# The first norm of a two-block transformer kernel fed from a second layout of x, with its root applied later

**Trace summary.** How to read it: one execution, slowest core, us unless ns; L and a number is a source line. 1 busy time by engine, 2 the same in 40 slices (tenths; PEclk the granted TensorE clock), 3 DMA queues, 4 the chain that set the end, 5 groups by cost and what they waited for, 6 DMA issues and landing times.

```text
span 1058.1 us, 13403 instructions
## 1 busy us (share of the span) xinstructions
PE 1040.7 (98%) x4968; PEld 856.7 (81%) x4968; DVE 704.7 (67%) x1021; ACT 418.2 (40%) x687; POOL 550.9 (52%) x401
## 2 busy tenths in 40 slices
PE   7999999999999999999999999999999999999997
PEld 5889887777877888778888888778888888888885
DVE  5664776865498764986788887386666657671652
ACT  6223557565554143644444432442323223231222
POOL 1688895999200065244344355535465545573541
PEclk9999999999999999999999999999999999999999
DMA  6445454352445932222222113313222232223222
GB/s 257 164 168 222 138 177 161 90 165 70 180 159 212 378 131 100 81 80 80 95 83 84 54 54 150 137 43 145 95 80 79 96 142 79 80 80 127 112 80 79
DMA packets 19612, 131.93 MB, mean 125 GB/s; under 512 B 3411, under 2 KB 3811, under 8 KB 13030
## 3 DMA queue, kind: packets, MB, share of 16 engines
q1 hardware_dynamic: 8784, 92.62, 23.2%
q0 software_dynamic: 6560, 27.27, 7.9%
q10 hardware_dynamic: 4214, 11.30, 2.9%
HBM read 124.90 MB, written 6.30 MB: 124 GB/s over the span
## 4 chain that ended last, share of the span: by engine, by line
PE 95%; DVE 2%; ACT 1%; issue 0%; DMA 0%; POOL 0%; POOLq 0%; ACTq 0%; DVEq 0%
PE bank L509 81%; PE bank L500 7%; PE bank L515 3%; PE bank L756 1%; PE bank L750 1%; PE bank L908 1%; PE bank L565 1%; PE bank L745 1%; DVE arena L2193 0%; DMA small<-small_in 0%; DVE arena L2196 0%; PE bank L917 0%; PE bank L757 0%; PE bank L873 0%; ACT arena L1193 0%
## 5 line engine op out<-in xcount | busy, mean ns | idle before, releaser
L1736 POOL TENSOR_TENSOR ring_parts<-ring,ring_parts 128x1024 fp32r<-128x1024 f32 x102 | 252.3, 2480 | 257.5 <-ACT ring_parts L1193 254.6
L509 PE MATMUL bank<-hT_parts,ring_parts 128*128 128x512 f32 x1344 | 339.1, 393 | 0.8 <-ACT hT_parts L1524 0.8
L1193 ACT ACTIVATE ring_parts<-ring 128x1024 fp32r<-128x1024 f32 (+2 forms) x163 | 168.5, 1042 | 387.6 <-PE bank L509 186.4
L509 PEld LDWEIGHTS bank<-hT_parts,ring_parts 128*128 128x128 f32 x1344 | 249.6, 188 | 54.7 <-ACT hT_parts L1524 2.4
L509 PE MATMUL bank<-ring_parts,hT_parts 128*128 128x512 f32 (+1 forms) x672 | 171.5, 379 | 1.0 <-POOL ring_parts L1736 0.6
L509 PE MATMUL bank<-ring_parts,arena_parts 128*128 128x512 f32 (+1 forms) x736 | 172.4, 386 | 0.0
L509 PEld LDWEIGHTS bank<-ring_parts,arena_parts 128*128 128x128 f32 x736 | 136.6, 188 | 27.9 <-DVE arena L2431 0.3
L509 PE MATMUL bank<-arena_parts,ring_parts 128*128 128x512 f32 x592 | 148.0, 391 | 0.3 <-DVE arena_parts L2300 0.3
L509 PEld LDWEIGHTS bank<-ring_parts,hT_parts 128*128 128x128 f32 x672 | 122.4, 188 | 22.8 <-POOL ring_parts L1736 1.0
L2537 DVE SCALAR_TENSOR_TENSOR arena<-bank,small,arena 128x441 f32<-128x441 f32 (+2 forms) x176 | 122.3, 695 | 21.0 <-DVE arena L2537 1.4
L509 PEld LDWEIGHTS bank<-arena_parts,ring_parts 128*128 128x128 f32 x592 | 111.0, 188 | 25.5 <-DVE arena_parts L2300 2.1
(11 more groups left out here) (222 smaller groups left out, 1096.0 us busy)
## 6 DMA issues: line engine op xcount, KB each, us to landing
ring<-weights_in SPq DMA_DIRECT2D x39, 2048.0 KB, 7.9
arena<-mod_w_in POOLq DMA_DIRECT2D x32, 512.0 KB, 4.1
arena<-mod_w_in POOLq DMA_DIRECT2D x8, 1024.0 KB, 6.6
x_sb<-x_in SPq DMA_DIRECT2D x4, 512.0 KB, 5.7
ring<-weights_in SPq DMA_DIRECT2D x4, 512.0 KB, 8.7
mod_spill<-mod_part POOLq DMA_DIRECT2D x16, 128.0 KB, 2.3
x_sb<-x_in ACTq DMA_DIRECT2D x4, 512.0 KB, 13.1
arena<-mod_spill ACTq DMA_DIRECT2D x1, 2048.0 KB, 8.9
```

Of the source, the lines that this page charges most:

```text
L509: ins = nc.tensor.matmul(out, l, r, start=start and n == 0, stop=stop and n == len(passes) - 1)
L1193: return nc.scalar.activation(out, in_, ACT.Copy)
L1736: return nc.gpsimd.tensor_tensor(part(low), low, part(high), ALU.subtract)
```

**Starting point.**

| | us |
|---|---|
| median of 3 runs | 1060.06 (1059.79 to 1060.25) |
| profiled execution | 1059.93 |
| its span | 1058.1 |
| TensorE busy | 1040.7 (98%) |
| VectorE busy | 704.7 (67%) |
| GpSimd busy | 550.9 (52%) |
| ScalarE busy | 418.2 (40%) |

**Computes.**

```python
def rms_norm(x, gain):
    y = xf * lax.rsqrt(jnp.mean(xf * xf, axis=-1, keepdims=True) + NORM_EPS)
    return (y * gain).astype(x.dtype)

h = rms_norm(x, norm_in[layer])
proj = h @ w_in[layer]
(dq, dk, dv, dgate, cq, ckv, kr, mgate, g_diff, g_mla) = jnp.split(proj, split_idx, axis=-1)
...
dq = apply_rope(dq, cos_d, sin_d)
dk = apply_rope(dk, cos_d, sin_d)
...
o_diff = o_diff * jax.nn.silu(dgate)
cq = rms_norm(cq, mla_q_norm[layer])
...
mod = jax.nn.silu(cond) @ w + b          # second block
```

**Change tried.**

- **x by features.** x is delivered a second time, turned by the host's layout (xT_d), in four quarters of 512 KB that go straight into x_low. SyncE loads quarter 0, piece 0 of the weights, quarter 1, piece 1, and so on, then the rest of the small constants, the other constants, and x by tokens (x_tok, where x1_norm was), ahead of chunk DK. The gain alone comes first, on ScalarE's queue.
- **First products.** VectorE forms hT = x times gain rounded and x_low from x_low itself, for each piece, and the piece's low part after it. TensorE takes each piece's 24 products together: high by high, low x, low weights. The 32 turns and the scaling are gone; the four keep_running are replaced by three products on a row of ones.
- **The root later.** ScalarE squares x_tok behind the first four splits. The root goes into rope tables of their own (by_root), as scale of ScalarE's input_out, dgate_out and fill_out, and, for the tiles by features, as a row rs_row: GpSimd writes the roots to DRAM after its step 1 and fetches them, spread over all partitions, behind its loop. scale_gate multiplies each of twelve gate tiles in its bank by that row on VectorE; one product of 128x2048 does the first four, whose sigmoid moves from i == 2 to i == 6.
- **VectorE's modulation steps.** Three of eight (MOD_EARLY) move from the gate stage to the start: after rope tile 4, after the rope loop, after the low part of piece 19. Their weights, 1 MB each, are fetched on GpSimd's queue behind its first two loads; the start of mod_g is set ahead of its loop. The other five stand after five pieces of the gate stage.
- **GpSimd's loop.** Each block of roots and the pause stand one step earlier.
- **Gate stage.** The network's layers and the last two split_output stand one piece later.

```diff
-MOD_AFTER = (9, 11, 13, 15, 16, 17, 18, 19)
-ROOTS_AFTER = (11, 21, 23, 25, 27)
-PAUSE_AFTER = 17
+MOD_EARLY = 3
+MOD_AFTER = (9, 13, 16, 17, 19)
+SGD_AFTER = 13
+ROOTS_AFTER = (10, 20, 22, 24, 26)
+PAUSE_AFTER = 16
+RS_ROW_AFTER = 1
...
+        modw_early = [at(24 + 8 * j, 2048, KD) for j in range(MOD_EARLY)]
...
+        cos_rs, sin_rs, nsin_rs = (at(66 + 0.5 * i, 128) for i in range(3))
...
+            sp.dma_start(x_low[:, 0:2, :], xT_d[:, 0:2 * SEQ].rearrange("p (k t) -> p k t", k=2)).then_inc(sem("first_x_in"), 16)
+            sp.dma_start(piece_parts(0)[0], stream_d[C_DQ][:, 0:PIECE]).then_inc(sem("first_weights_in"), 16)
+            for p in range(1, PIECES):
+                sp.dma_start(x_low[:, 2 * p:2 * p + 2, :],
+                             xT_d[:, 2 * p * SEQ:(2 * p + 2) * SEQ].rearrange("p (k t) -> p k t", k=2)).then_inc(sem(f"first_landed{p}"), 16)
                 sp.dma_start(piece_parts(p)[0], stream_d[C_DQ][:, p * PIECE:(p + 1) * PIECE]).then_inc(sem(f"first_landed{p}"), 16)
+            sp.dma_start(small[:, KD:], small_d[:, KD:]).then_inc(sem("constants_in"), 16)
...
+            for m in range(TT):
+                sp.dma_start(x_tok[:, m, :], x_d[m * P:(m + 1) * P, :]).then_inc(sem(f"x_in{m}"), 16)
...
+            pe.wait_ge(sem("dve_step"), 1)
+            for n in (512, 512, 256):
+                nc.tensor.matmul(bank[7][:, 0:n], row[:, 0:P], row[:, 0:n], start=True, stop=True)
...
+                for q in range(PIECES):
+                    low, high = piece_parts(q)
+                    for i in range(2):
+                        k = 2 * q + i
+                        pe.wait_ge(sem("n1_high"), k + 1)
...
+                        for m in range(TT):
...
+                            product3(bank[4 + m], [(tok(k, m),)], [(high[:, i * 512:(i + 1) * 512],)],
+                                     start=k == 0, stop=False, terms=((0, 0),))
+                    for i in range(2):
+                        k = 2 * q + i
+                        pe.wait_ge(sem("input_split"), low_at("n1", k))
...
+                            product3(bank[4 + m], [(None, x_low[:, k, tokens])], [(high[:, i * 512:(i + 1) * 512], None)],
+                                     start=False, stop=False, terms=((1, 0),))
+                    pe.wait_ge(sem("piece_low"), q + 1)
...
+                        product3(bank[4 + m], [(tok(2 * q + i, m), None) for i in range(2)],
+                                 [(None, low[:, i * 512:(i + 1) * 512]) for i in range(2)],
+                                 start=False, stop=q == PIECES - 1, terms=((0, 1),)).then_inc(sem("in_done"), 1)
...
+                if p == 0:
...
+                        copy(part(high[:, s]), low[:, s]).then_inc(sem("piece_high" if k else "half_high"), 1)
...
+            act.dma_start(small[:, 0:KD], small_d[:, 0:KD]).then_inc(sem("gain_in"), 16)
+            for p in range(PIECES):
+                split_high(p)
             for m in range(TT):
                 wait(f"x_in{m}", 16)
-                square(x_sb[:, m, :], SS + m, "n1", m)
...
+                if i == 0:
+                    split_high(4)
...
+                nc.scalar.activation(dst, src, ACT.Identity, scale=st(RS + m)).then_inc(sem("in_out"), 1)
...
-            for p in range(4, 15):
+            for p in range(5, 15):
                 split_high(p)
+            wait("roots", TT)
...
+                nc.scalar.activation(dgate[:, m, :], bank[4 + m], ACT.Silu, scale=st(RS + m)).then_inc(sem("dgate_out"), 1)
...
+                    ins = nc.scalar.activation(mgate[:, u, :], bank[FILL_BANK[u]], ACT.Identity, scale=st(RS + u))
...
-                wait("gate_done", i + 1)
+                wait("gate_scaled", i + 1 + (i >= 6))
...
-                if i == 2:
-                    nc.scalar.activation(sgd[:, 0:4, :], sgd[:, 0:4, :], ACT.Sigmoid).then_inc(sem("sgd_ready"), 1)
+                if i == 6:
+                    wait("gate_scaled", 7)
+                    nc.scalar.activation(sgd[:, 0:4, :], sgd[:, 0:4, :], ACT.Sigmoid).then_inc(sem("gates_ready"), 1)
...
+            link(nc.gpsimd.memset(mod_g[:], 0.0))
+            pool.dma_start(mod_g[0:1, :, :].rearrange("p a b -> p (a b)"), mod_b_d).then_inc(sem("mod_b_in"), 16)
...
+            def load_early(j):
+                pool.dma_start(modw_early[j], dve_weights(j)).then_inc(sem("mod_b_in"), 16)
...
+            for j in range(MOD_EARLY):
+                load_early(j)
...
+                if j == RS_ROW_AFTER:
+                    wait("roots", TT)
+                    pool.dma_start(rs_row_d.rearrange("a (m p) -> p (a m)", p=P), st(RS, TT),
+                                   allow_slow_non_contiguous=True).then_inc(sem("rs_row_moved"), 16)
                 if j == ROOTS_AFTER[0]:
                     latent_roots()
...
-            link(nc.gpsimd.memset(mod_g[:], 0.0))
-            pool.dma_start(mod_g[0:1, :, :].rearrange("p a b -> p (a b)"), mod_b_d).then_inc(sem("mod_b_in"), 16)
+            wait("rs_row_moved", 16)
+            wait("scores_done", UNITS)
+            pool.dma_start(rs_row, rs_row_d.partition_broadcast(P).rearrange("p a d -> p (a d)")).then_inc(sem("rs_row_moved"), 16)
...
+            link(V.memset(row[:, 0:SEQ], 1.0))
+            wait("gain_in", 16)
+            for p in range(PIECES):
+                for k in (2 * p, 2 * p + 1):
...
+                    V.tensor_scalar(part(hT[:, k, :]), x_low[:, k, :], sm("norm_in", k), None, ALU.mult).then_inc(sem("n1_high"), 1)
+                for k in (2 * p, 2 * p + 1):
+                    wait("n1_high", k + 1)
+                    V.scalar_tensor_tensor(out=part(x_low[:, k, :]), in0=x_low[:, k, :], scalar=sm("norm_in", k),
+                                           in1=part(hT[:, k, :]), op0=ALU.mult, op1=ALU.subtract).then_inc(sem("input_split"), 1)
                 split_low(p)
...
+            def by_root(out, t):
+                rs = st(RS, TT).unsqueeze(2).broadcast_to([P, TT, HALF])
+                return V.tensor_tensor(out.rearrange("p (m c) -> p m c", m=TT), t.rearrange("p (m c) -> p m c", m=TT), rs, ALU.mult)
...
+                if j < MOD_EARLY:
+                    w = modw_early[j]
+                    wait("mod_b_in", 16 * (1 + MOD_EARLY))
...
+            split_low(4)
+            wait("roots", TT)
+            by_root(nsin_rs, nsin_t)
+            by_root(sin_rs, sin_t)
             wait("rope_table", 2)
-            for p in range(4, 8):
+            link(by_root(cos_rs, cos_t))
+            for p in range(5, 8):
...
-                rope_tile(roped[i // 4][:, i % 4, :], in_bank(i), i % 4, 8).then_inc(sem("rope_out"), 1)
+                rope_tile(roped[i // 4][:, i % 4, :], in_bank(i), i % 4, 8,
+                          tables=(nsin_rs, sin_rs, cos_rs)).then_inc(sem("rope_out"), 1)
+                if i == 4:
+                    wait("cond_ready", 1)
+                    mod_chunk(0)
                 split_low(8 + i)
+            mod_chunk(1)
             for p in range(16, 24):
                 split_low(p)
+                if p == 19:
+                    mod_chunk(2)
...
+            def scale_gate(i):
+                wait("gate_done", i + 1)
+                V.tensor_tensor(bank[i % 4], bank[i % 4], rs_row, ALU.mult).then_inc(sem("gate_scaled"), 1)
+
             for p in range(FIRST_GATE + 6, FIRST_PD + 4):
+                if p == FIRST_GATE + 8:
+                    wait("rs_row_moved", 32)
+                if p >= FIRST_GATE + 8:
+                    scale_gate(p - FIRST_GATE - 8)
                 split_low(p)
-                if p in (FIRST_GATE + 8, FIRST_GATE + 9):
-                    split_output(p - FIRST_GATE + UNITS - 10)
-                if p - FIRST_GATE - 7 in NET_AFTER:
-                    net_layer(NET_AFTER.index(p - FIRST_GATE - 7))
+                if p - FIRST_GATE == SGD_AFTER:
+                    wait("fill_out", UNITS)
+                    first_four = sgd[:, 0:4, :]
+                    V.tensor_tensor(first_four, first_four, rs_row.unsqueeze(1).broadcast_to([P, 4, SEQ]),
+                                    ALU.mult).then_inc(sem("gate_scaled"), 1)
+                if p in (FIRST_GATE + 9, FIRST_GATE + 10):
+                    split_output(p - FIRST_GATE + UNITS - 11)
+                if p - FIRST_GATE - 8 in NET_AFTER:
+                    net_layer(NET_AFTER.index(p - FIRST_GATE - 8))
                 if p - FIRST_GATE in MOD_AFTER:
-                    mod_chunk(MOD_AFTER.index(p - FIRST_GATE))
+                    mod_chunk(MOD_EARLY + MOD_AFTER.index(p - FIRST_GATE))
```

151 lines of the change are left out of this document (61 added, 90 removed).

**Estimate beforehand.** TensorE, busy 98% of the span, was taken as the bound, with 16 us of its start not products. Terms -9.5 + 0.3 + 3.4 + 0.9 = -4.9 gave 1055.0, or 1055.2 on the median's scale; range 1050.5 to 1060.5.

**After the run.** New time over old: 0.9934, so faster.

The changed kernel takes 1053.47 us (median of four, 1052.57 to 1054.02), the kernel before 1059.92 beside it; the ratio is 0.9934, 95% interval 0.9922 to 0.9946: 6.45 us faster, where 4.9 were forecast. The profiled execution took 1053.36 us with a span of 1051.6, against 1059.93 and 1058.1.

What follows compares the result with a forecast made beforehand.

Steps and rivals of the forecast that it cites:

- my own sign against the forecast: Sign of a wrong forecast: the eight modulation products after rope tile 4 at half a us each, then 1051.8.
- The fit with the sine in time: Case where early modulation steps cause no rope wait and the gate-stage sine is not late either: put at 1050.5.
- The way to the first product: Start: first product at 6.3 without root or turns, chunk 0 ending 9.5 us earlier; bounds 8.5 to 10.3.
- the cover of 1.2 us: Start: chunk 1's first low part ready at 27.1 against 28.3 when needed; cost 0, bounds 0 to 1.5.
- The clock at the start: Start: TensorE's clock should be about risen by 6.3; 0.3 us charged, bounds 0 to 2.
- The step at the rope: After rope tile 4: early modulation step 2.5 us late plus 0.9 for loads; TensorE waits 3.4, bounds 0 to 12.
- the steps fit: Rival, chance 0.24: GpSimd between instructions or awaiting a load, step under 7 us, no rope wait: 1051.8.
- The price of 9.8: Early modulation step on VectorE taken at 9.8 us beside GpSimd, between 4.1 with GpSimd idle and 18.
- GpSimd's roots and the row of roots: GpSimd's loop: moved root blocks keep pace and the row arrives before the first gate tile; cost 0, bounds 0 to 2.
- The second and third step: Early modulation steps before splits 16 and 20: about 10 us of room each, so cost 0 at 9.8 us.
- The gate stage: Before the second network layer: reordered VectorE work makes the sine end at 301.8, TensorE waits 0.9 us; bounds 0 to 3.
- Slower: Rival, chance 0.06: at 13 us a step, rope and next two steps lose 12.6 for a gain of 8.3: 1064.4.

**Why the prediction came out.**

The time lies in the range, and the sign and rough size are right, but three terms of the sum were off and partly made up for each other. In part this was luck: my own sign against the forecast, the eight products at half a us each, came true. Without the rope's 3.4 the sum gave 1051.8. What lies between that and 1053.47 is 1.0 us that the start gained less, 0.32 at the turns, 0.63 of a slower rhythm behind them that the sum did not have, and 0.5 that I did not follow, less 0.67 in the gate stage. (The fit with the sine in time should have read 1050.9, 1051.8 less 0.9, and not 1050.5.)

- **The way to the first product** (9.5): 8.2 at the turns. The first product came at 7.10, not 6.3: the weights were there at 6.3, not 5.7. And the cover of 1.2 us for the next chunk's first low part was none: 0.38 us of waiting. The pace within the chunk, 24 products for each piece before the next, was right.
- **The clock at the start** (0.3, bounds 0 to 2): 0.1 in the profiled execution, 1.4 to 1.7 in others. With whole first transfers it is one or the other, not a value between.
- **The step at the rope** (3.4): 0.32. Here the forecast's mechanism did not happen and the rival *the steps fit* did, as it was worded: GpSimd was waiting for a load. The price of 9.8 beside a working GpSimd was right, though: 8.35 and 8.75 for the second and third step, 8.08 to 10.03 for the first where it was shifted onto one. What I could not read from the trace of before was when GpSimd would stand still; that it did so just then was luck. The other part of the term, 0.9 us for the early loads, was too small: they did delay chunk 2's weights by the 4 us that I named. The chain of the changed kernel (start, us, what) has them land 12.0 us after issue, against 7.8 in the run with all steps late, whose first split waits for them to 38.48 (second fence, in a timeline of ScalarE of that run). VectorE's idle stretches did not swallow that: taken against TensorE's turns, rope tile 4 ended 2.7 us later than in the kernel before (at 58.68, for 64.20 less 8.21), and 0.8 later in the run without the loads (at 57.89, for 64.20 less 7.15). The last tile ended at 74.44, 1.8 us late by the same reckoning, and that took up the slack of 1.7 at the turns.

```profile
29.18 11.99 DMA ring<-weights_in
```

```profile
38.48 1.06 ACT L1200 ACTIVATE ring_parts<-ring 128x1024 fp32r<-128x1024 f32 x1 [6.71 <-DMA ring<-weights_in]
```

- **GpSimd's roots and the row of roots** (0): the roots cost nothing, as put. The write of the row was not priced as a transfer, and it held up the latent weights by some 0.5 to 5 us; in the changed kernel the step hides that.
- **The second and third step** (0): covered, as put. But TensorE took 0.63 us more from the first turns to the second (33.11 - 0.32 = 32.79 for 32.16 us). The steps are not the reason: without the warm-up they took 8.10 and 8.37 us there, and TensorE 32.15.
- **The gate stage** (0.9): 0.23. TensorE was 7.12 us ahead there. The step began at 279.06, 0.5 us earlier than my walk had it (286.7 less 7.12), the layer ended 0.7 us earlier (290.80, for 298.6 less 7.12), and the wait is smaller by that. The mechanism was right, the size too large.
- **Slower**: its mechanism is real. At rope tile 4 the wait was priced about right (a step of 10.03 us in the run with the other order: 10.03 - 7.3 + 0.9 = 3.6 put, 2.83 measured), but from turn to turn that run took 37.31 us for 32.16, so 2.3 us more went to the lower clock and the slower rhythm, which were not in the sum; the clock I had named. One tile later, with the cover gone, 9.87 us a step are enough for 1064.49, where I had it decide from 11.6.

Left over are 0.2 us between the second turns and the network, beside the 0.23 of the sine, and 0.33 us behind it, which I did not follow.

**What to carry to other kernels.**

A shorter start is worth what the next engine's order lets through: look there for an instruction that waits for something late ahead of work that is ready (here one low part, whose weights come late, ahead of three rope tiles). An elementwise step with both inputs in SBUF took 8 to 10 us beside a working GpSimd for 4.1 alone, and where it meets GpSimd changes with a microsecond of the start; so put it where it has that cover, not in an idle stretch that just fits. Price a transfer of single 4-byte elements from a trace that has one, and by what comes behind it, not by its 2 KB.

**What the runs showed of the hardware.**

- By the durations of its products TensorE was at its upper level either from the first product on (first eight in 2.1 us) or only from 10.4 to 10.7 us on (3.55 to 3.75, in three profiled executions), with the same warm-up and whole first transfers ahead of it. The granted clock read 1.00 in both cases. In the run with the longer warm-up, five executions lay within 0.7 us.
- After waits of 6.73 and 1.81 us among the turns the granted clock read 0.50 from 80 to 84 us and was back at 88. It also fell with one wait of 3.17 us (two early steps: 0.76 from 76 to 80) and with one of 2.06 (GpSimd held: 0.72). It stayed at 1.00 after 1.63 us (two early steps and halves) and after the 0.3 us of the changed kernel. The Trainium skill (TensorE: Matmul & The Clock Gate, HAM oscillation) warns of idle gaps between matmuls; the run with the step after tile 5 shows one.
- The 192 products of 352 columns between the turns (turns included, what they took beyond 1.91 us left out) took 32.15 to 32.16 us in the five kernels without a wait at the first turns, before among them. They took 32.79 in the changed kernel and in the one that only moves the row, which both waited 0.3 us there, and 32.78 and 32.80 in the two runs with halves, which waited 0.39 and 1.63. The granted clock read 1.00 in all of them. Early steps ran in three of the five and in all four others. That the wait sets the slower rhythm is only argued from this, and how it would do so is open.
